# Decoder trunk on one core: small constant loads issued later, the first modulation rows turned one by one, the first evictions split two and two

## The diff under test

Four edits, all in the work of layer 0's first stage and in the small loads.

1. GpSimd issues the loads for lambda (`lvec`, `subg`) and the bias and gain rows (`browA`, `row5`, `nrowA`, `browB`, `nrowB`) behind the first projection tile (`proj_done` 1), and the router's and retention's constants (`rw`, `rb`, `gn`) behind the store of the first three rows; the four selects of `decay` come ahead of all of these.
2. Row 0 is turned by itself, between the third and the fourth tile of row 1, and row 1 after it, in banks of their own; so VectorE finishes row 0 first.
3. VectorE evicts pairs 0 and 1 of the first transposed input, ScalarE pairs 2 and 3 (before: VectorE 1, ScalarE 0, 2 and 3).
4. The small operations of lambda on VectorE and ScalarE stand some tiles later.

```diff
@@ gpsimd
-            for q in range(4):
-                pool.dma_start(browB[...], ada_b[1:2]...).then_inc(rowsB_in, 16)
-                ... nrowB loads
+            pool.wait_ge(decay_exp, RET_HEADS)
+            for hd in range(RET_HEADS):
+                ins = nc.gpsimd.affine_select(out=decay[:, hd, :], in_=decay[:, hd, :], compare_op=ALU.is_ge, fill=0.0, ...)
+            ins.then_inc(decay_ready, 1)
+            pool.wait_ge(proj_done, 1)
             for i, v in enumerate((da_lq1, da_lk1, da_lq2, da_lk2)):
                 pool.dma_start(lvec[:, i, :], v.broadcast_to([P, DA_DH])).then_inc(consts_in, 16)
             pool.dma_start(subg[:, :], da_subln.rearrange("a p -> p a"), allow_slow_non_contiguous=True).then_inc(consts_in, 16)
             ... browA, row5, nrowA loads
-            pool.wait_ge(decay_exp, RET_HEADS)
-            ... the four selects
+            ... browB and nrowB loads
+            store_rows(0, 2, 3, 3)
             ... rw, rb, gn loads
-            store_rows(0, 2, 3, 3)
             store_rows(1, 0, 2, 5)
@@ scalar: evict_hT
-                by_act, by_dve = ((0, 2, 3), (1,)) if n == 0 else ((0, 2), (1, 3))
+                by_act, by_dve = ((2, 3), (0, 1)) if n == 0 else ((0, 2), (1, 3))
...
-                evict(0)
+                evict(by_act[0])
                 round_high(0)
-                evict(2)
-                round_high(1)
                 if n == 0:
-                    evict(3)
+                    round_high(1)
+                evict(by_act[1])
+                if n > 0:
+                    round_high(1)
                 round_high(2)
                 round_high(3)
@@ scalar
             round_w("mix_in", 0, 1)
-            act.wait_ge(lam_sums, 1)
-            nc.scalar.activation(lexp[:, :], lsum[:, :], ACT.Exp).then_inc(lam_exp, 1)
...
             evict_proj0(1)
+            act.wait_ge(lam_sums, 1)
+            nc.scalar.activation(lexp[:, :], lsum[:, :], ACT.Exp).then_inc(lam_exp, 1)
             exps(0)
@@ tensor
-            ada(0, 0, banks[4][:, 0:256])
+            ada(0, 0, banks[6][:, 0:256])
             pe.wait_ge(pool_consts, 1)
             turn_h()
-            ada(0, 1, banks[4][:, 256:512])
-
-            pe.wait_ge(row0_ready, 2)
-            for s in range(2):
+
+            def turn_row0(s):
+                pe.wait_ge(row0_ready, s + 1)
                 for k in range(KD):
                     for q in range(4):
-                        ins = nc.tensor.matmul(banks[5][32 * q:32 * q + 32, KD * s + k:KD * s + k + 1],
+                        ins = nc.tensor.matmul(banks[5 + 2 * s][32 * q:32 * q + 32, k:k + 1],
                                                mrow0[:, s, k:256:KD], ident[:, 32 * q:32 * q + 1], start=True, stop=True)
-            ins.then_inc(rows0_turned, 1)
+                ins.then_inc(rows0_turned, 1)
+
+            ada(0, 1, banks[4][:, 0:256], range(KD - 2))
+            turn_row0(0)
+            ada(0, 1, banks[4][:, 0:256], range(KD - 2, KD))
+            turn_row0(1)
@@ vector: evict_hT
+                if n == 0:
+                    evict(0)
                 evict(1)
                 if n == 0:
                     low_part("mix_in", 0, 0)
@@ vector
             dve.wait_ge(rows0_in, 16 * 8)
+            dve.wait_ge(ada_done, 1)
+            nc.vector.tensor_tensor(mrow0[:, 0, :], banks[6][:, 0:256], brow0[:, 0, :], ALU.add).then_inc(row0_ready, 1)
+            dve.wait_ge(rows0_turned, 1)
+            nc.vector.tensor_copy(mod_T[:, 0, 0, :], banks[5][:, 0:KD])
             dve.wait_ge(ada_done, 2)
             ... row 1: add the bias, then (1 + row) * gain
-            nc.vector.tensor_tensor(mrow0[:, 0, :], banks[4][:, 0:256], brow0[:, 0, :], ALU.add).then_inc(row0_ready, 1)
-            dve.wait_ge(rows0_turned, 1)
-            nc.vector.tensor_copy(mod_T[:, 0, 0:2, :], banks[5][:, 0:2 * KD]...).then_inc(mod_T_in[0], 1)
+            dve.wait_ge(rows0_turned, 2)
+            nc.vector.tensor_copy(mod_T[:, 0, 1, :], banks[7][:, 0:KD]).then_inc(mod_T_in[0], 1)
             evict_hT()
...
             low_part("mix_in", 0, 1)
-            dve.wait_ge(consts_in, 16 * 5)
-            ... lprod, lsum (lambda's sums), subs
-            dve.wait_ge(lam_exp, 1)
-            ... nlam
...
             low_part("mix_in", 0, 2)
             low_part("mix_in", 0, 3)
+            dve.wait_ge(consts_in, 16 * 5)
+            ... lprod, lsum (lambda's sums), subs
             mask_scores(0)
             mask_scores(1)
+            dve.wait_ge(lam_exp, 1)
+            ... nlam
```

More of the change, by code:

```diff
@@ L514, in _ @@
                                allow_small_or_imprecise_dtypes=True).then_inc(decay_arg, 1)
-            for q in range(4):
[L516 to L519, removed]
+            pool.wait_ge(decay_exp, RET_HEADS)
+            for hd in range(RET_HEADS):
+                ins = nc.gpsimd.affine_select(out=decay[:, hd, :], in_=decay[:, hd, :], compare_op=ALU.is_ge, fill=0.0,
+                                              base=0, pattern=[[1, T]], channel_multiplier=-1)
+            ins.then_inc(decay_ready, 1)
+            pool.wait_ge(proj_done, 1)
             for i, v in enumerate((da_lq1, da_lk1, da_lq2, da_lk2)):
@@ L527, in _ @@
                 pool.dma_start(nrowA[32 * q:32 * q + 1, 0, :], norm_ffn[0:1, 256 * q:256 * (q + 1)]).then_inc(rowsA_in, 16)
-            pool.wait_ge(decay_exp, RET_HEADS)
[L529 to L532, removed]
+            for q in range(4):
+                pool.dma_start(browB[32 * q:32 * q + 1, :, :],
+                               ada_b[1:2].rearrange("a (s q n) -> q a s n", s=6, q=4)[q]).then_inc(rowsB_in, 16)
+                for i, g in enumerate((norm_mix, norm_ffn)):
+                    pool.dma_start(nrowB[32 * q:32 * q + 1, i, :], g[1:2, 256 * q:256 * (q + 1)]).then_inc(rowsB_in, 16)
+            store_rows(0, 2, 3, 3)
             for l in range(DEPTH):
@@ L664, in round_high @@
                     if m in by_act:
-                        act.wait_ge(hT_act, (2 * n + 1 if n else 0) + by_act.index(m) + 1)
+                        act.wait_ge(hT_act, 2 * n + by_act.index(m) + 1)
                     else:
-                        act.wait_ge(hT_dve, (2 * n - 1 if n else 0) + by_dve.index(m) + 1)
+                        act.wait_ge(hT_dve, 2 * n + by_dve.index(m) + 1)
                     nc.scalar.copy(hT_hi[:, 2 * m:2 * m + 2, :], hT_full[:, 2 * m:2 * m + 2, :]).then_inc(hT_rounded, 1)
                 act.wait_ge(mod_T_in[n], 1 if n == 0 else 16)
-                evict(0)
+                evict(by_act[0])
                 round_high(0)
-                evict(2)
-                round_high(1)
                 if n == 0:
-                    evict(3)
+                    round_high(1)
+                evict(by_act[1])
+                if n > 0:
+                    round_high(1)
                 round_high(2)
@@ L1699, in _ @@
             dve.wait_ge(rows0_in, 16 * 8)
+            dve.wait_ge(ada_done, 1)
+            nc.vector.tensor_tensor(mrow0[:, 0, :], banks[6][:, 0:256], brow0[:, 0, :], ALU.add).then_inc(row0_ready, 1)
+            dve.wait_ge(rows0_turned, 1)
+            nc.vector.tensor_copy(mod_T[:, 0, 0, :], banks[5][:, 0:KD])
             dve.wait_ge(ada_done, 2)
-            step(nc.vector.tensor_tensor(mrow0[:, 1, :], banks[4][:, 256:512], brow0[:, 1, :], ALU.add))
+            step(nc.vector.tensor_tensor(mrow0[:, 1, :], banks[4][:, 0:256], brow0[:, 1, :], ALU.add))
             nc.vector.scalar_tensor_tensor(out=mrow0[:, 1, :], in0=mrow0[:, 1, :], scalar=1.0, in1=nrow0[:, 0, :],
                                            op0=ALU.add, op1=ALU.mult).then_inc(row0_ready, 1)
-            nc.vector.tensor_tensor(mrow0[:, 0, :], banks[4][:, 0:256], brow0[:, 0, :], ALU.add).then_inc(row0_ready, 1)
-            dve.wait_ge(rows0_turned, 1)
-            nc.vector.tensor_copy(mod_T[:, 0, 0:2, :], banks[5][:, 0:2 * KD].rearrange("p (s k) -> p s k", s=2)
-                                  ).then_inc(mod_T_in[0], 1)
+            dve.wait_ge(rows0_turned, 2)
+            nc.vector.tensor_copy(mod_T[:, 0, 1, :], banks[7][:, 0:KD]).then_inc(mod_T_in[0], 1)
             evict_hT()
@@ L1732, in _ @@
             low_part("mix_in", 0, 1)
-            dve.wait_ge(consts_in, 16 * 5)
-            step(nc.vector.tensor_tensor(lprod, lvec[:, 0:4:2, :], lvec[:, 1:4:2, :], ALU.mult))
-            nc.vector.tensor_reduce(lsum[:, :], lprod, AX_X, ALU.add).then_inc(lam_sums, 1)
-            nc.vector.tensor_scalar(subs[:, :], subg[:, :], 1.0 - LAM_INIT, None, ALU.mult)
-            dve.wait_ge(lam_exp, 1)
-            step(nc.vector.tensor_tensor(nlam[:, :], lexp[:, 1:2], lexp[:, 0:1], ALU.subtract))
-            step(nc.vector.tensor_scalar(nlam[:, :], nlam[:, :], -LAM_INIT, None, ALU.add))
             def finish_a(n):
@@ L1773, in _ @@
             low_part("mix_in", 0, 3)
+            dve.wait_ge(consts_in, 16 * 5)
+            step(nc.vector.tensor_tensor(lprod, lvec[:, 0:4:2, :], lvec[:, 1:4:2, :], ALU.mult))
```

(5 more changed lines are left out.)

## What the kernel has to compute

```python
def reference(x, c, norm_mix, ...):
    for i in range(DEPTH):                                     # 2 layers
        mod = jax.nn.silu(c) @ ada_w[i] + ada_b[i]             # 6 rows of 1024
        sh_a, sc_a, g_a, sh_f, sc_f, g_f = jnp.split(mod[:, None, :], 6, axis=-1)
        h = rmsnorm(x, norm_mix[i]) * (1.0 + sc_a) + sh_a
        # layer 0: differential attention (8 heads, lambda from four small vectors)
        # layer 1: retention (4 heads, a decay matrix per head)
        x = x + g_a * mixer(h)
        h = rmsnorm(x, norm_ffn[i]) * (1.0 + sc_f) + sh_f
        x = x + g_f * moe(h, router_w[i], router_b[i], ...)    # 64 experts, 8 per token, and a shared one
    return rmsnorm(x, final_norm)
```

## The kernel as it stood

| | before |
|---|---|
| median of 3 runs | 1394.67 us (1392.83 to 1395.39) |
| profiled execution, its own time | 1393.1 us |
| span in the profile | 1391.4 us |
| TensorE (PE) busy | 1313.5 us, 94% |
| VectorE (DVE) busy | 548.2 us, 39% |
| ScalarE (ACT) busy | 454.8 us, 33% |
| GpSimd (POOL) busy | 225.0 us, 16% |
| moved by DMA | 516.06 MB, mean 371 GB/s |

### One profiled run, no edit

How to read it: one execution, slowest core, us unless ns; L and a number is a source line. 1 busy time by engine, 2 the same in 40 slices (tenths; PEclk the granted TensorE clock), 3 DMA queues, 4 the chain that set the end, 5 groups by cost and what they waited for, 6 DMA issues and landing times.

```text
span 1391.4 us, 33166 instructions
## 1 busy us (share of the span) xinstructions
PE 1313.5 (94%) x11837; PEld 863.8 (62%) x11838; DVE 548.2 (39%) x1263; ACT 454.8 (33%) x926; POOL 225.0 (16%) x684
## 2 busy tenths in 40 slices
PE   4899899999999999899899999999999999999986
PEld 2788675555555555554598898755555565555653
DVE  1665684323332322222644365753323233223324
ACT  3444552222222222122544554622222222222222
POOL 8200102111111211111200000021111111112110
PEclk8899999999999999999999999999999999999998
DMA  9998989999999999999996344599999999999995
GB/s 353 332 361 318 404 367 403 421 422 422 422 422 422 421 422 422 422 422 421 378 372 210 122 152 151 210 416 380 421 422 422 422 422 422 422 422 422 422 422 210
DMA packets 109881, 516.06 MB, mean 371 GB/s; under 512 B 10280, under 2 KB 39072, under 8 KB 59904
## 3 DMA queue, kind: packets, MB, share of 16 engines
q1 hardware_dynamic: 105824, 509.64, 91.2%
q0 software_dynamic: 3296, 3.50, 0.9%
q10 hardware_dynamic: 704, 2.10, 0.4%
HBM read 514.11 MB, written 1.09 MB: 370 GB/s over the span
## 4 chain that ended last, share of the span: by engine, by line
PE 64%; SPq 14%; DMA 11%; DVE 6%; ACT 3%; issue 3%; DVEq 0%; ACTq 0%
PE bank L1002 16%; PE bank L1207 13%; SPq L364 7%; PE bank L1174 7%; PE bank L1133 7%; PE bank L1235 6%; PE bank L1210 6%; SPq L367 5%; DMA mods<-in_exp_w_dram 4%; DMA ring<-in_exp_w_dram 4%; PE bank L1241 3%; PE bank L976 2%; DVE ring_r L1513 1%; DMA ring<-in_ada_w_dram 1%; DMA ring<-in_sh_w_dram 1%
## 5 line engine op out<-in xcount | busy, mean ns | idle before, releaser
L1207 PE MATMUL bank<-ring,arena 128*64 128x512 f32 x768 | 183.7, 613 | 15.9 <-DMA ring<-in_exp_w_dram 15.9
L1174 PEld LDWEIGHTS bank<-arena 128*128 128x128 bf16 x3264 | 142.1, 98 | 55.5 <-issue 55.5
L1133 PE MATMUL bank<-arena_r 128*128 128x512 f32 x560 | 160.1, 422 | 3.0 <-DVE arena_r L1689 3.0
L1682 DVE SCALAR_TENSOR_TENSOR arena<-bank,arena 128x128 f32<-128x128 f32 x103 | 32.9, 348 | 326.3 <-ACT arena L761 326.3
L1689 DVE TENSOR_TENSOR arena_r<-bank,arena_r 128x512 fp32r<-128x512 f32 x136 | 94.1, 692 | 154.1 <-ACT arena_r L768 154.1
L1174 PE MATMUL bank<-arena 128*128 128x64 bf16 (+1 forms) x3264 | 151.8, 207 | 0.0
L761 ACT ACTIVATE arena<-bank 128x256 f32<-128x256 f32 (+1 forms) x68 | 22.6, 332 | 386.6 <-PE bank L1207 278.8
L578 POOL TENSOR_TENSOR arena<-arena,pass_base 128x2 f32 x136 | 26.2, 215 | 735.0 <-PE bank L1182 568.8
L1207 PEld LDWEIGHTS bank<-ring,arena 128*64 128x64 f32 x768 | 69.1, 141 | 110.0 <-issue 102.2
L768 ACT CAST arena_r<-bank 128x512 fp32r<-128x512 f32 x136 | 79.6, 586 | 175.3 <-PE bank L1235 112.4
L1002 PE MATMUL bank<-HH_r,ring_r 128*128 128x256 f32 x448 | 127.5, 285 | 0.0
(11 more groups left out here) (279 smaller groups left out, 2114.3 us busy)
## 6 DMA issues: line engine op xcount, KB each, us to landing
ring<-in_exp_w_dram SPq DMA_DIRECT2D x264, 1024.0 KB, 24.3
ring<-in_ada_w_dram SPq DMA_DIRECT2D x48, 1024.0 KB, 12.3
mods<-in_exp_w_dram SPq DMA_DIRECT2D x40, 1024.0 KB, 25.2
HH<-in_exp_w_dram SPq DMA_DIRECT2D x40, 1024.0 KB, 21.3
arena<-in_exp_w_dram SPq DMA_DIRECT2D x40, 1024.0 KB, 26.0
ring<-in_ret_w_in_dram SPq DMA_DIRECT2D x24, 1024.0 KB, 12.9
ring<-in_da_w_in_dram SPq DMA_DIRECT2D x12, 1024.0 KB, 15.8
ring<-in_ret_w_out_dram SPq DMA_DIRECT2D x8, 1024.0 KB, 4.9
```

The costliest lines, as they stand in the source:

```text
L1133: ins = nc.tensor.matmul(banks[4 + NH * tc + hf][:, :], S[:, P * tc:P * tc + P], y[:, r, 512 * hf:512 * hf + 512], start=False, stop=(last ...
L1174: ins = nc.tensor.matmul(banks[2 - 2 * half][:, P * kk:P * kk + 2 * W], parts[:, tc, r, P * (4 * half + kk):P * (4 * half + kk + 1)], Pg[: ...
L1207: ins = nc.tensor.matmul(banks[1][W * i:W * i + W, :], xg[:, k, W * i:W * i + W], w13[j][:, k, :, :], start=(k == 0), stop=(k == KD - 1))
```

## A guess before measuring

One chain to the end, started by weight arrival, TensorE, VectorE and ScalarE, passes shifts on. Terms -1.1 + 0.7 + 0.7 + 1.3 = +1.6 us, taken as +0.9 for slack, gave 1395.5 us, range 1391.0 to 1399.0.

## Timing with the edit

The kernel needs nearly the same time, 0.3% more.

| | before | after |
|---|---|---|
| median | 1392.68 us (1389.65 to 1395.39) | 1396.62 us (1394.58 to 1398.39) |
| ratio after / before | | 1.003, 95% interval 1.0023 to 1.0037 |
| profiled execution, its own time | 1393.1 us | 1397.92 us |
| span in the profile | 1391.4 us | 1396.2 us |
| TensorE busy | 1313.5 us | 1319.8 us |

The median of before is that of the runs beside the changed kernel; the interval of the ratio is 3.2 to 5.2 us. The change makes the kernel slower by 3.9 us. VectorE and ScalarE are busy for nearly the same time. So busy times do not name the cause, and the waits have to.

A forecast was written before the change was run, and what follows sets the result against it.

The forecast's parts named there:

- within 0.2%: Whole kernel: the case that the time stays within 0.2% of before, chance 0.57.
- slower at 0.23: Whole kernel: the case that the change makes it slower, beyond 0.2%, chance 0.23.
- Start of the first projection: First 60 us: shorter turn 0.8 and first low part 1.26 us gained, second eviction 0.99 us lost; 1.1 us earlier.
- Lambda: Ahead of the score masks at 57.75 us: sums add about 0.7 us, waiting for constants 0 to 1.5 us.
- The router's constants: Near 125 us, in the full weight stream: 0.5 MB of router weights at some 410 GB/s cost 1.3 us.
- Part of it may vanish in slack: Whole chain: part of the summed +1.6 us may be absorbed, so +0.9 us was taken.

## Looking back

### Why the prediction was right in direction, and what it mis-sized

The kernel got slower by 3.9 us, 1396.62 against 1392.68 us (ratio 1.003, interval 1.0023 to 1.0037). The forecast was 1395.5 us, 0.8 us over the median of three runs known then, with "within 0.2%" as the likeliest case and slower at 0.23; the case that came is the slower one. That the time lies only 1.1 us from the forecast is partly luck: the base known then, 1394.67 us, was 2.0 us above the median of 20 runs, and the change itself was nearly five times the forecast one.

The main cause is the place of the router's and retention's constants behind the store of the first three rows, near 130 us, where the stream of weight tiles is full. There they make the output projection's first tile late: the wait for it grew from 2.0 to 6.2 us. With these loads alone put back to 61 us the changed kernel took 1392.44 us, 4.2 us less and level with before (ratio 0.9998, interval 0.9985 to 1.001). Moved late in the kernel before, they alone cost 2.4 us (interval 0.7 to 3.9 us). The runs are too few to say whether these two sizes, 4.2 and 2.4 us, really differ.

**Start of the first projection: forecast 1.1 us earlier, measured 1.44 us between the two profiles.** The forecast took half of the turn of the rows off the path, added an eviction, and shortened the first low part, because GpSimd's four selects no longer run beside it. It starts at 37.80 instead of 39.24 us. The turn on the path fell from 2.20 to 1.24 us, the evictions on VectorE rose from 0.99 to 1.90 us, and the first low part fell from 1.95 to 0.61 us. That last and largest gain is partly luck of one execution. In the profile of before the first of the four low parts took 2.02 us beside the selects and the others 0.68 us. In the profile of the kernel before with only the late constants moved, the selects stood at the same place, but each low part took 0.88 us, the selects took 3.23 instead of 1.44 us, and the first projection started at 37.80 us, as early as in the changed kernel. The Trainium skill (GPSIMD Engine Reference, 1. Specifications) says that GpSimd's interfaces to SBUF are shared with VectorE, with contention for instructions that read two SBUF inputs. The low part is such an instruction, and the traces agree that the two meet: 2.02 or 0.88 us beside the selects, 0.69 us without them.

**Lambda: forecast 0.7 us of operations and 0 to 1.5 us of waiting, an unsteady term.** In the profile of the changed kernel VectorE waited 0.83 us for the last of these constants, the operations took 0.59 us, and the masks came 0.69 us later than before: 0.63 us of the earlier start had been lost at the low clock (last section). In four other executions with the same order of work up to there (variants of the changed kernel that differ only in the late constants) the masks came at 55.9 to 56.9 us, with a wait of 0 to 0.61 us, and with the order of the kernel before at 57.67 us and at 55.66 us. One profile does not fix a difference of this size. In time, all edits but the late constants come to nothing (1392.44 us, as above), and with lambda's loads and operations at their old place as well the kernel took 1390.94 against 1392.87 us before (ratio 0.9979, interval 0.9965 to 0.9993).

**The router's constants: forecast 1.3 us, measured 4.2 us in the wait.** This is the term that was mis-sized. It priced the 0.5 MB of router weights by the stream's byte rate, 410 GB/s, and left the rest out. With only the weights late the wait grew by 2.5 us, twice the price by bytes. With only the two 32 KB broadcasts of the router biases late it grew by 1.7 us, where 64 KB at 410 GB/s are 0.16 us. The time of the transfer engines comes nearer: from 128 to 152 us GpSimd's queue moved 0.61 of 8.64 MB, 7%, in 12.2% of the engines' time, 2.9 of 24 us. With the weights alone late its share was 9.0%, 2.2 us, and with the broadcasts alone 6.2%, 1.5 us. While the rate was down with the broadcasts alone, from 133 to 137 us, the engines were not idle: their share was 1.01, at 251 GB/s. With all three late the stream's own packets ran slower too: 7.99 MB in a share of 89.6% are 0.089 MB per percent, against 0.096 before (9.74 MB in 101.4%). The trace of the kernel before held a better price: there the same loads, with a few small ones beside them, took 13.8% of the engines' time from 36 to 60 us, 3.3 us.

The Trainium skill (DMA: Bandwidth & Descriptors, Specifications) gives 512 bytes as the least size of a transfer at full rate, which made the weights' runs of 256 bytes in SBUF the suspect. No run here shows a price for it: in runs of 2 KB the kernel took 1396.90 us, and only 0.6 us of the wait went. With the weights alone late only 17 more packets than before were under 512 bytes.

The same page (Bandwidth, the measured table) has 0.95 us for a 64 KB load from GpSimd and calls transfers under 64 KB dominated by their descriptors. The two late broadcasts, 32 KB each, agree with that in kind only: the wait grew by 1.7 us, far more than their bytes, but a wait is not the duration that the table gives.

**"Part of it may vanish in slack": it did not.** The stream is full from 130 to 190 us in the kernel before, at 401 to 426 GB/s in each 10 us. In the profiles a delay of the first output projection tile therefore reaches the shared weights (4.55 us later) and the routed experts (5.5 us), and 4.8 us are left at the end of the span. At 61 us the engines were no less busy: with the constants there, their share was 1.06 from 60 to 70 us. But the stream had idle time behind that place, with a share of 0.90 from 90 to 100 us and 0.52 from 110 to 120 us, and the wait for the output projection's tile stayed at 1.9 us. That this idle time took up the delay is argued from these rows; no run isolates it.

Open is what makes the engines slow while the broadcasts run, and what the 4-byte gains cost alone.

### What to carry to other kernels

A load that is moved is paid for where it lands: before it goes behind "when there is time", read from the trace whether the stream has idle time between the new place and the next tile that something waits for. At 130 us it had none, at 61 us it had. Price small loads by the share of the transfer engines' time that their queue takes in the trace, not by their bytes, and do not leave out the smallest: of the two kinds tested alone, the broadcasts of one short row cost far more per byte. When a tile's wait ends the chain in a full stream, the growth of that one wait tells variants apart better than the whole time does: with these constants early it was 1.9 to 2.0 us in three profiles in which the masks started anywhere from 55.9 to 58.7 us.

### What the runs showed of the hardware

- Two broadcasts of 256 bytes to 128 partitions, 64 KB in all, took the rate of all queues from about 410 to 123 GB/s in the lowest slice of 0.6 us, and 1.5 us of stream (0.62 MB) with it.
- With the same four selects on GpSimd beside them, four low parts on VectorE took 2.02 us and three times 0.68 us in one execution, with the selects at 1.44 us, and four times 0.88 us in another, with the selects at 3.23 us.
- The first projection started 1.44 us earlier, but its first eviction came only 0.81 us earlier (46.47 instead of 47.28 us). The granted clock was 0.50 (1.2 GHz) from 34 to 42 us in both profiles, behind a stretch in which TensorE waited, and 0.54 to 0.55 in the slice from 42 to 44 us. So the earlier start put more of the first tile's products at the low clock. In the execution with the late constants early the clock was already 0.67 from 40 to 42 us.
